# Two portions of transfers in the opening, low parts taken before the next wait, memory rows and taps transposed in later units

### What does this kernel compute?

```python
for l in range(DEPTH):
    h = rms_norm(x, norm1_g[l])
    proj = h @ w_in[l]              # q, k, v, indexer, GLU, memory queries, gates
    ...
    m = rms_norm(mem, mem_norm_g[l])          # 256 memory tokens
    mkv = (m @ w_mem_kv[l]).reshape(B, M, 2, MEM_HEADS, HEAD_DIM)
    ...
    y = lax.conv_general_dilated(u, conv_w[:, None, :], ...)   # 31 taps
    ...
    x = x + merged @ w_out[l]
    x = x + jnp.square(jax.nn.relu(rms_norm(x, norm2_g[l]) @ w_up[l])) @ w_down[l]
```

### What was edited?

The first weight chunk is loaded in two halves with a semaphore each. Blocks of the input are issued when the gain of block 0 (for block 1) or the weight chunk of two blocks before (for blocks 2 and 3) has landed, where each waited for the block before. In layer 0 the parts of a normed block are evicted two units after its transpose instead of three, and on VectorE the scaling of the next block comes after that eviction. TensorE does six more transposes of the identity after the first block's. The memory's transposes move from units 16 to 23 to units 17 to 33, the taps' from 6 to 10, and the sums of squares to other units.

```diff
-MEM_FILL = [[20, 21, 22, 23], [16, 17, 18, 19]]
+MEM_FILL = [[28, 29, 32, 33], [17, 20, 24, 25]]
 MEM_ORDER = [1, 0]
-TAPS_FILL = 6
+TAPS_FILL = 10
...
-WARM = 18
+WARM, WARM_ON = 18, 6
 
 def taken_at(f, l):
-    return f[0] + (3 if l == 0 and f[1] == "norm" else EMPTY_AFTER)
+    return f[0] + (2 if l == 0 and f[1] == "norm" else EMPTY_AFTER)
...
-FIRST_SQUARES, FIRST_MEAN, FIRST_TURNS = [2, 4, 6, 8], 10, 9
-MEM_SQUARES, MEM_SCALED, MEM_MEAN = [11, 12], [12, 13], 14
+FIRST_SQUARES, FIRST_MEAN, FIRST_TURNS = [3, 5, 7, 8], 10, 9
+MEM_SQUARES, MEM_SCALED, MEM_MEAN = [12, 14], [13, 15], 16
...
                     if l == 0 and q < CB:
                         cols = slice(q * COL, (q + 1) * COL)
-                        if q > 0:
-                            sp.wait_ge(x_in[q - 1], 16)
+                        if q == 1:
+                            sp.wait_ge(first_gain[0], 16)
+                            sp.sem_inc(waited, 1)
+                        if q > 1:
+                            sp.wait_ge(landed[q - 2], 16)
                             sp.sem_inc(waited, 1)
                         sp.dma_start(gain[:, cols], rows(norm1_g[0, cols])).then_inc(first_gain[q], 16)
                         sp.dma_start(x_tok[:, :, cols], x_rows[:, :, cols]).then_inc(x_in[q], 16)
+                    if l == 0 and q == 0:
+                        sp.wait_ge(lo_ready, here.next("unit", 2))
+                        sp.sem_inc(waited, 1)
+                        for half, there in enumerate((landed[0], first_rest)):
+                            ks = slice(2 * half, 2 * half + 2)
+                            sp.dma_start(raw[:, 0, ks, 0:w], view[l, c, :, ks, c0:c0 + w]).then_inc(there, 16)
+                        continue
                     load(q % CHUNKS, view[l, c, :, :, c0:c0 + w])
...
             for t in range(T):
                 norm_fill(0, t)
+            for i in range(WARM_ON):
+                pe.transpose(sc[:, 0, 0, 0:P], ident[:, :], ident[:, :])
...
+                if u == 1 and here.now("unit") == 1:
+                    act.wait_ge(first_rest, 16)
                 act.wait_ge(unit_done, here.next("unit"))
...
                     split(n % UNITS, width_of(FRONT_UNITS[n][0]))
-                    if l == 0 and n in (0, 2, 4):
-                        first_scale(n // 2 + 1)
                     if l == 0 and n == FIRST_TURNS:
                         turn_tables()
...
                     side(n, l)
+                    if l == 0 and n in (0, 2, 4):
+                        first_scale(n // 2 + 1)
```

More of the change, by code:

```diff
@@ L386, in build @@
         x_in = [sem(f"x_in{b}") for b in range(CB)]
+        first_rest = sem("first_rest")
         first_gain = [sem(f"first_gain{b}") for b in range(CB)]
```

### What did one profiled run look like?

How to read it: one execution, slowest core, us unless ns; L and a number is a source line. 1 busy time by engine, 2 the same in 40 slices (tenths; PEclk the granted TensorE clock), 3 DMA queues, 4 the chain that set the end, 5 groups by cost and what they waited for, 6 DMA issues and landing times.

```text
span 2883.8 us, 34304 instructions
## 1 busy us (share of the span) xinstructions
PE 2863.0 (99%) x13866; PEld 2394.9 (83%) x13866; DVE 1747.9 (61%) x1850; ACT 1428.3 (50%) x1871; POOL 182.6 (6%) x205
## 2 busy tenths in 40 slices
PE   8999999999999999999999999999999999999999
PEld 6878888888888888888888888888888888888887
DVE  5688656555655655555566876556556556555554
ACT  5777644444443444434447776444444444344443
POOL 1114200000000000000001251000000000000000
PEclk9999999999999999999999999999999999999999
DMA  8555566756756656565566455667566565565654
GB/s 294 187 170 177 163 191 204 238 187 203 214 189 192 185 194 187 191 191 184 182 227 205 155 187 164 199 207 236 190 197 182 191 191 188 192 187 190 190 189 146
DMA packets 340303, 557.86 MB, mean 193 GB/s; under 512 B 13200, under 2 KB 144272, under 8 KB 337968
## 3 DMA queue, kind: packets, MB, share of 16 engines
q1 hardware_dynamic: 334400, 526.68, 56.2%
q0 software_dynamic: 5744, 28.97, 3.5%
HBM read 549.32 MB, written 6.29 MB: 193 GB/s over the span
## 4 chain that ended last, share of the span: by engine, by line
PE 98%; DMA 1%; ACT 0%; DVE 0%; POOL 0%; issue 0%; SPq 0%; ACTq 0%; POOLq 0%
PE acc L575 23%; PE acc L577 23%; PE acc L576 23%; PE acc L591 17%; PE acc L592 8%; PE tp L604 2%; DMA x_tok<-in_x 1%; PE sc L665 0%; DMA head_gain<-in_mk_norm_g 0%; PE sc L654 0%; PE tp L680 0%; ACT hi L867 0%; PE sc L651 0%; PE tp L677 0%; DVE lo L1162 0%; DVE bT_lo L1170 0%
## 5 line engine op out<-in xcount | busy, mean ns | idle before, releaser
L1162 DVE TENSOR_TENSOR lo<-raw,hi 128x1024 fp32r<-128x1024 f32 x1008 | 1235.5, 1227 | 1078.2 <-ACT hi L867 1068.7
L867 ACT ACTIVATE hi<-raw 128x1024 fp32r<-128x1024 f32 x1008 | 1056.2, 1049 | 1387.1 <-PE acc L577 985.1
L591 PE MATMUL acc<-hT,hi 128*128 128x512 f32 x2048 | 724.2, 399 | 0.0
L592 PE MATMUL acc<-hT,lo 128*128 128x256 f32 x2048 | 575.2, 281 | 0.0
L575 PE MATMUL acc<-hi,bT_hi 128*128 128x512 f32 x1408 | 552.3, 392 | 0.0
L577 PE MATMUL acc<-hi,bT_lo 128*128 128x512 f32 x1408 | 548.5, 390 | 0.0
L576 PE MATMUL acc<-lo,bT_hi 128*128 128x512 f32 x1408 | 548.0, 389 | 0.0
L575 PE MATMUL acc<-hi,hT 128*128 128x512 f32 x1280 | 511.8, 400 | 6.3 <-DVE hT L1170 3.3
L577 PE MATMUL acc<-hi,hT 128*128 128x512 f32 x1280 | 501.7, 392 | 0.0
L576 PE MATMUL acc<-lo,hT 128*128 128x512 f32 x1280 | 500.8, 391 | 0.0
L591 PEld LDWEIGHTS acc<-hT,hi 128*128 128x128 f32 x2048 | 384.8, 188 | 95.9
(11 more groups left out here) (234 smaller groups left out, 1632.9 us busy)
## 6 DMA issues: line engine op xcount, KB each, us to landing
raw<-in_w_in SPq DMA_DIRECT2D x160, 1024.0 KB, 5.1
raw<-in_w_up SPq DMA_DIRECT2D x128, 1024.0 KB, 5.5
raw<-in_w_down SPq DMA_DIRECT2D x128, 1024.0 KB, 5.1
raw<-in_w_out SPq DMA_DIRECT2D x32, 1024.0 KB, 5.1
raw<-in_w_mem_kv SPq DMA_DIRECT2D x16, 1024.0 KB, 5.1
raw<-in_w_attn_o SPq DMA_DIRECT2D x16, 1024.0 KB, 5.1
raw<-in_w_conv_o SPq DMA_DIRECT2D x8, 1024.0 KB, 5.1
raw<-in_w_mem_o SPq DMA_DIRECT2D x8, 1024.0 KB, 5.1
```

The lines of the kernel that those rows point to most:

```text
L591: pe.matmul(acc[:, pair, j, :], w1, hT[:, :, kt, :], start=first, stop=last, skip_group_check=True)
L592: mm = pe.matmul(acc[:, pair, j, 0:SEQ], w2, hT_hi[:, kt], start=False, stop=last, skip_group_check=True)
L867: act.activation(hi[:, u % 4, :, 0:w], raw[:, c, 2 * (u % 2):2 * (u % 2) + 2, 0:w], ACT.Copy).then_inc(hi_ready, 1)
L1162: dve.tensor_tensor(lo[:, u % 4, :, 0:w], raw[:, u // 2, 2 * (u % 2):2 * (u % 2) + 2, 0:w], hi[:, u % 4, :, 0:w].bitcast(F32), ALU.subtrac ...
```

### How long did it take before?

| | |
|---|---|
| median of 3 runs | 2887.16 us (2885.14 to 2887.61) |
| the profiled execution, its time | 2885.7 us |
| its span | 2883.8 us |
| TensorE busy | 2863.0 us (99%) |
| VectorE busy | 1747.9 us (61%) |
| ScalarE busy | 1428.3 us (50%) |
| bytes per second over the span | 193 GB/s |

### What happened to the run time?

Run time stayed within half a per cent, down by 0.48%.

The changed kernel took 2873.23 us (median of 5 runs, 2871.7 to 2873.96) against 2886.99 us before in the same comparison (5 runs, 2884.9 to 2887.61): a ratio of 0.9952, with a 95% interval of 0.994 to 0.9963. The profiled execution took 2873.13 us with a span of 2871.3 us, 12.5 us less than the 2883.8 us before.

What follows compares the result with a forecast made beforehand. TensorE sets the time, busy 2863.0 of 2883.8 us, so only its idle gaps and their clock effect can be won. Gains 3.3 + 1.6 + 0.7 + 1.9 + 2.0 + 2.8 = 12.3 us, less 1.3, net 11: 2876 us, between 2871 and 2882.

Steps and rivals of the forecast that it cites:

- the first unit's clock: Opening, first unit's twelve matmuls: 5.26 us against 2.7 at full speed; six transposes shorten idleness, winning 0.7 of 2.5 us.
- the memory rows: Four waits for the memory's low parts, both layers, 3.6 us: spread-out fills mostly remove them, 2.8 us won.
- what was given back: TensorE reaches the 367 GB/s transfer stretch some 9 us earlier, transfers gain about 5, slack about 3: 1.3 us lost.
- the low clock behind the taps' gap: Before the taps: four units later, 1.9 us of waiting goes, and about 2.0 us of lower clock behind it.
- the 3.3 us gap: Opening, unit 2's wait for block 1's low part: all 3.3 us go, plus 1.6 us of lower clock after it.
- The rival on the slower side: Transfers and ScalarE open 3 us gaps in each layer and opening, block 0 lands 5 us later: 2893 us; slower 0.03.

Runs made afterwards that it cites:

- the halves: Later memory and tap transposes alone on the kernel before: 2878.01 us; the changed kernel with those transposes in their old units: 2877.94 us.

### Why was the prediction right, and which terms were off?

Forecast were 2876 us with a range of 2871 to 2882, and 12.3 us of gain less 1.3 us given back. Measured were 2873.23 us, 13.8 us less than before (12.5 us by the spans of the two profiled executions). The mechanism held in the main; the first unit's clock, the memory rows and what was given back were mis-sized, the low clock behind the taps' gap slightly.

**The main cause.** The input comes in four blocks and the weights in chunks of two units, and all are split into a high part (ScalarE) and a low part (VectorE) before TensorE multiplies. Nothing but TensorE's idle gaps and the low clock behind them was removed. Its waits for block 1's low part (3.3 us), for the tap rows (1.9 us) and for the memory's low parts (3.6 us in four places) all vanished. The opening brought 7.8 us, read at the transposes of block 3 (34.92 us before, 27.12 us after). The other 4.7 us came behind it, 2.7 us net in the front of layer 0 and 2.0 us in layer 1. With the memory's and the taps' transposes in their old units the kernel had a span of 2875.3 us, 4.0 us more than the changed kernel, but 1.9 of these arose in the opening, where the first unit fell to the lower clock in that execution. Times of TensorE by stage, us, one execution of each kernel:

| kernel | block 3's transposes start at | from there to layer 0's key rows | from there to the end |
|---|---|---|---|
| before | 34.92 | 83.37 | 2765.5 |
| changed | 27.12 | 80.65 | 2763.5 |
| only the later transposes | 34.05 | 79.11 | 2763.5 |
| the changed opening alone | 28.98 | 80.79 | 2765.5 |
| changed, but VectorE's old order | 30.71 | 77.13 | 2763.6 |
| changed, but the input's write issued later | 28.87 | 77.13 | 2763.6 |

**What made the opening faster.** The forecast gave the 3.3 us gap to two edits together: the low part taken ahead of the wait, and block 1 in flight with block 0. By the end of this kernel only the second shows. With the input blocks issued one after the other again the span was 2877.2 us, 5.9 us longer (1.1 us of it by slower transposes of block 0 in that execution; the medians differ by 5.3 us); with VectorE's old order and late eviction it was 2871.4 us against 2871.3. The old order did make TensorE wait 1.8 us before unit 2, but that time came back at the late weight chunks. What the order is worth where the chunks come in time was not measured.

**The first unit's clock, sized wrong.** The step said that the 1.9 us gap before the taps had lowered the clock, so that only 0.7 us of 2.5 would be won by shortening the idle stretch ahead of the first unit. In the profiled execution the stretch was 2.4 us, the granted clock stayed at 1.00, and block 1's transposes came 2.4 us earlier: the full amount. That is not a reliable gain. Two other kernels with the same six transposes and the same 2.38 us of idleness fell to the lower level inside the first unit (granted clock 0.62 and 0.68 over it); a third kept the full clock. And without the six the kernel took 2872.59 us, no longer than with them.

**The taps.** The forecast was 1.9 us of waiting and about 2.0 us of lower clock. The wait went. The clock behind it had been 0.68 over 5.4 us in the kernel before, which is 1.7 us, also gone:

```profile
43.00:48.40 5.40, 5.03 (x18) 4.02 (x19) 1.77 (x5) 2.06 (x5) 0.72 (x1) 0.68 1.03 418
```

**The memory rows, sized low.** Fear of a loaded ScalarE cut 3.6 us to 2.8. In layer 1 no wait is left in the front and 2.0 us were gained, where the two waits had lasted 1.5 us. ScalarE, busy 16.6 of 20 us between 80 and 100 us and as much in the next 20 us, had the time.

**What was given back, sized low.** The step said that TensorE would come some 9 us early to a stretch where transfers fill the DMA engines, with a slack of 3 us, and lose 1.3 us. It lost 3.5 us: a weight chunk that landed at 52.2 us left ScalarE standing 4.4 us and TensorE with three new gaps. With 2 MB of writes moved out of that stretch the chunk landed 4.35 us earlier, the three gaps vanished, and the same work took 19.5 us instead of 23.1. The forecast counted the late chunk alone; behind it stood the memory's squares and scaling, which turned one gap into three. Nor does the whole price hang on the faster opening: with the later transposes alone 2.0 us were lost in the same way (79.1 us from block 3's transposes to the key rows, against 77.1 us in the two kernels where no unit's weights are split late). Whether there the moved sums or the shut gap before the taps made the split late, no run separates.

**Why the halves don't add up.** By themselves they save 7.1 and 8.5 us, together 12.5 and not 15.6. Of the 3.1 us, 2.6 us are the gap before the taps, which the faster opening already shortens and which is so counted twice; 1.5 us are late chunks (3.5 us lost against 2.0); and 1.0 us runs the other way, as the changed kernel's opening gained 7.8 us and the halves' 5.9 and 0.9 us.

The first-unit gain (1.7 us above the forecast) and the larger loss at the chunks (2.2 us) nearly cancel, so the good total rests partly on two errors of opposite sign. The rival on the slower side, new gaps in each layer and in the opening (3 us and 2 us of lower clock each) and block 0 5 us later, adds up to 20 us, which on 2876 us is 2896 us and not the 2893 us it gave; no new gap came in the opening or in layer 1, and the first unit started at 11.59 us as before.

### What carries over to other kernels?

Where transfers run below their full rate in an opening, fill them first: what isn't moved there is missing tens of microseconds later, and an engine order that costs 2 us upstream of a full stretch of transfers may cost nothing at the end. Before counting a removed wait in full, look for the next stretch where the DMA share is at its top, and measure its slack with the work that stands behind the late chunk, not with the chunk alone. Writes that nobody waits for soon belong behind that stretch. And before adding what two parts of a change save, look for a gap that both of them shorten.

### What did the runs show of the hardware?

- The same idle stretch does not always have the same effect on TensorE's clock. After 2.38 us of idleness the first unit ran wholly at 2.4 GHz in the changed kernel, and in the kernel with the later write fell to 1.2 GHz after a few matmuls, with the same instructions on TensorE up to there. Of the four kernels with 2.38 us two kept the full clock and two fell. Nor does a longer gap always cost more: after 1.84 us (VectorE's old order) and 1.93 us (the kernel before, ahead of the taps) TensorE fell to the lower level, and after 3.07 us at 60.47 us (the kernel with the blocks issued one after the other) it ran on at full clock, its next twelve matmuls starting within 2.7 us. One stretch of each, the first unit in the kernel after and then in the kernel with the later write (granted clock third from the end):

```profile
11.50:14.50 3.00, 2.91 (x13) 2.39 (x14) 2.21 (x2) 0.56 (x1) 0.00 (x0) 1.00 1.06 391
```

```profile
11.70:16.20 4.50, 4.43 (x13) 3.43 (x14) 3.24 (x3) 1.06 (x1) 0.00 (x0) 0.62 1.05 387
```

  The Trainium skill, in "TensorE: Matmul & The Clock Gate", section "What's actually happening", says that the number of matmuls at the lower level is run-variable; these traces, of two kernels with the same instructions on TensorE up to there, agree, with a first unit at 1.00 in one and at 0.62 in the other.
- Reading weights, memory rows and gains and writing the input at once, the core moved 419 and 418 GB/s in two stretches of 5 us (40 to 50 us, kernel after). The Trainium skill, in "DMA: Bandwidth & Descriptors", section "Where 436 GB/s comes from", puts the ceiling of the ports at 435 GB/s and that of one core's share of the memory at about 358; these stretches lie under the first and above the second, so here, with one core of the chip at work, the measurement decides against the second as a bound.
